# Expert weights in halves of a unit: one ring slot a transfer, one semaphore and one release each

## The chip, the cores and the metric

The kernel runs on one core of a Trainium2 chip. The metric is the time of one execution on the device, in microseconds (us); the median of a few runs is given. An execution has been profiled beside them.

Names used: PE is TensorE (PEld its weight loads), DVE VectorE, ACT ScalarE, POOL GpSimd, SP SyncE, which here only issues transfers and waits. SBUF is the memory on the core with 128 partitions, PSUM the accumulators of PE. 16 DMA engines serve all queues of the core, and every large transfer is spread over the 16.

## The reference, cut to what matters

One layer of a hybrid block on x (512 tokens x 2048, float32): sliding-window attention and a multi-scale pool, an output projection, cross-attention to 256 memory tokens, and then a mixture of 32 experts with the best 2 for each token. The change is in the last part:

```python
def hierarchical_moe(h, rg_w, rg_b, re_w, re_b, w_gate, w_up, w_down):
    ...
    xs = ht[slot_tok].reshape(n_blocks, MOE_BLOCK, D)

    def expert_block(args):
        xb, e = args
        return (jax.nn.silu(xb @ w_gate[e]) * (xb @ w_up[e])) @ w_down[e]

    ys = lax.map(expert_block, (xs, blk_expert)).reshape(P, D)
    ys = ys * slot_gate[:, None].astype(ys.dtype)
    out = jax.ops.segment_sum(ys, slot_tok, num_segments=T)
```

w_gate and w_up are 32 x 2048 x 512, w_down 32 x 512 x 2048, all float32: 12.6 MB an expert, some 400 MB in all, each used for at most 64 tokens at a time here.

## The kernel before

The first 700 us are the dense parts and the router. They end with a table (`table_ready`) of which tokens go to which expert. Then come 32 blocks of 64 token slots, block b being expert b. Blocks are done in pairs (`par` 0 and 1). If an expert had more than 64 tokens there would be further blocks; the count of these, `more`, is read from the table.

**Weights.** An expert is six units of 2 MB: u = 0 and 2 are the two halves of the rows of w_gate, u = 1 and 3 those of w_up, 4 and 5 those of w_down. A unit is 4096 floats in each of 128 partitions, one contiguous run of 16 KB in HBM for each partition. `weight_ring` has 12 slots of 2048 floats (`CHK`), so a unit takes two slots and the ring holds exactly one expert. SP loads unit u of expert b as soon as PE has used unit u of expert b - 1: it waits on the semaphore `used`, which PE raises once a unit, and issues one transfer, which raises `landed` of the unit's first slot by 16 when it has landed. The first three experts are special: expert 0's unit 3 lies in other buffers (`first_up`), so that expert 1's can be loaded early; expert 1's and 2's first half gates and some further halves are loaded by half a unit with semaphores of their own. Experts 30 and 31 (`LAST_UNITS`) have an order of their own in which w_down is loaded by halves of the columns and comes last.

**A block on PE** (`block_pe`). `gate_up` multiplies the 64 gathered token columns (`xsT`) with gate and up: two sweeps c = 0, 1, and in each, for kk = 0 to 7, one matmul with unit 2c (gate) and one with unit 2c + 1 (up). Gate and up are thus used side by side, and PE waits for both units at kk = 0 and releases both at kk = 7. Then `turn_gu` transposes, ACT and DVE form silu(gate) x up, and `down` multiplies with units 4 and 5, two k-tiles (f) each. In the first block of a pair PE also adds the pair before to the tokens (`spread_parts`, L2242, with DVE adding into `residual`), so that block has some 10 us of work more than the second.

**Tokens on POOL** (`pair_columns`). For each pair, POOL has the 128 token numbers in SBUF (`first_row`), reads them into registers and copies one column of 16 x 128 values for each (L713) into `xsT`. The numbers of the next pair are fetched from `ids_dram` by one DMA of 512 bytes while the second block of a pair is being copied.

The program is written with one instruction stream for each engine, all waits by hand; the loops over pairs are real loops (`Fori`) on each engine.

Of the kernel before, what the change touches and what calls it, by code (L numbers as in the profile page):

```python
# [19 lines left out]
ds = bass.ds  # L20
# [42 lines left out]
def hybrid_block(nc, x, mem, mix_norm_g, w_in, q_norm_g, k_norm_g, sink_logits, pool_w, pool_scale,  # L63
# [5 lines left out]
    with ExitStack() as ctx:  # L69
# [157 lines left out]
        half_gate_in = [sem("second_gate_half_in"), sem("third_gate_half_in")]  # L227
        first_used = sem("first_halves_used")
# [112 lines left out]
        pair_ids_in = sem("pair_ids_in")  # L341
# [9 lines left out]
        last_pieces_in = [sem("last_gate_piece_in"), sem("last_up_piece_in")]  # L351
# [108 lines left out]

        LAST_UNITS = [(e, u) for e in (NE - 2, NE - 1) for u in range(4)]
# [16 lines left out]
        def _(sp):  # L478
# [36 lines left out]
            sp.dma_start(second_gate, expert_unit(1, 0)[:, 0:CHK]).then_inc(half_gate_in[0], 16)  # L515
# [15 lines left out]
            def load_half(e, u, half):  # L531
                part = slice(half * CHK, (half + 1) * CHK)
                sp.dma_start(unit(u)[:, part], expert_unit(e, u)[:, part]).then_inc(landed[unit_slot(u)], 16)
# [14 lines left out]
            with sp.If(more < 1):  # L548
                for k, (e, u) in enumerate(LAST_UNITS):
                    s = unit_slot(k % 6)  # L550
                    sp.wait_ge(used, (NE - 2) * 6 + (UE - 6 + k + 1))
                    if u >= 4:
                        rows = KF if k < 11 else 2
                        cols = unit(k % 6).rearrange("p (f n) -> p f n", n=1024)
                        of_half = slice((u - 4) * 1024, (u - 3) * 1024)
                        sp.dma_start(cols[:, 0:rows, :], last_down_v[e, :, 0:rows, of_half]).then_inc(landed[s], 16)
                        if k == 11:
                            sp.dma_start(cols[:, 2:KF, :], last_down_v[e, :, 2:KF, of_half]).then_inc(last_rows_in, 16)
                    elif k not in (6, 7):
                        sp.dma_start(unit(k % 6), expert_unit(e, u)).then_inc(landed[s], 16)  # L560
                    elif k == 7:
                        for piece in range(2):
                            for side in range(2):
                                part = slice(piece * CHK, (piece + 1) * CHK)
                                sp.dma_start(unit(side)[:, part], expert_unit(e, 2 + side)[:, part]
                                             ).then_inc(landed[unit_slot(side)] if piece == 0 else last_pieces_in[side], 16)
# [15 lines left out]
        def _(pool):  # L582
# [145 lines left out]
            def load_ids(it):  # L728
                pool.dma_start(first_row[0:1, :], ids_dram[ds(it, 1), :]).then_inc(pair_ids_in, 16)

            def pair_columns(it):
                landed_ids = pool.to_reg(it * 16)
                pool.wait_ge(pair_ids_in, landed_ids)
                for par in range(2):
                    copy_columns(first_row[0:1, par * SLOTS:(par + 1) * SLOTS], par, 0, block_rows,
                                 free=pool.to_reg(it * 2 + par - 1), loaded=(lambda: load_ids(it + 1)) if par else None)

            load_ids(1)
# [9 lines left out]
        def _(act):  # L748
# [333 lines left out]
            def gate_act(b, units=4):  # L1082

                act.wait_ge(used, b * 6 + (UE + units))
# [7 lines left out]
            def down_act(b, par, high=y_hi, units=6):  # L1092
                act.wait_ge(used, b * 6 + (UE + units))
# [27 lines left out]
            with act.If(more < 1):  # L1121
                gate_act(NE - 2)
                gate_act(NE - 1, units=2)
# [637 lines left out]
        def _(pe):  # L1761
# [453 lines left out]
            def expert_landed(b, u):  # L2215
                s = unit_slot(u)
                if isinstance(b, int) and b in (1, 2) and u == 0:
                    pe.wait_ge(half_gate_in[b - 1], 16)
                if isinstance(b, int) and b == 0 and u == 3:
                    pe.wait_ge(first_up_in, 16 * 3)  # L2220
                else:
                    loads = 1
                    if u == 3:
                        loads -= 1
                    if u == 1 and not (isinstance(b, int) and b < 1):
                        loads += 1
# [36 lines left out]
            def gate_up(b, par, place=None, between=None):  # L2263
# [5 lines left out]
                for c in range(2):  # L2269
                    if c == 1 and between is not None:  # L2270
                        between()
                    for kk in range(8):
                        k = 8 * c + kk
                        for side in range(2):
# [4 lines left out]
                            if kk == 0:  # L2279
                                expert_landed(e, u)  # L2280
                            if place == 4 and c == 1 and kk == 4:
                                pe.wait_ge(last_pieces_in[side], 16)
                            ins = mm(ps[side * SLOTS:(side + 1) * SLOTS, 0, :], xsT[:, k, par * SLOTS:(par + 1) * SLOTS],  # L2283
                                     gate_up_weights(e, u, kk), start=(k == 0), stop=(k == KD - 1), skip_group_check=True)
                            if isinstance(b, int) and b == 0 and c == 0 and kk == 3:
                                ins.then_inc(first_used, 1)
                            if kk == 7:
# [8 lines left out]
            def down(b, place=None):  # L2296
                pe.wait_ge(act_ready, b + 1)
                wait_past(pe, y_dve, b * 2)
                for f in range(KF):
# [3 lines left out]
                    if f % 2 == 0:  # L2303
                        expert_landed(e, u)
# [6 lines left out]
                    if f % 2 == 1:  # L2311
                        ins.then_inc(used, 1)
# [19 lines left out]
            def last_blocks():  # L2332
# [28 lines left out]
                def last_down_of(d):  # L2361
# [4 lines left out]
                    for f in range(KF):  # L2366
                        if f == 0:
                            expert_landed(NE - 1, at)
# [80 lines left out]
```

## Time and profile before

| | |
|---|---|
| runs | 1703.46 us median of 3 (1702.97 to 1706.2) |
| profiled execution | 1699.97 us, span of its instructions 1698.2 us |
| PE busy | 1550.6 us (91%) |
| DVE, ACT, POOL busy | 604.2, 364.7, 451.5 us |
| moved by DMA | 472.66 MB, mean 278 GB/s |
| granted TensorE clock, mean | 0.976 |
| chain that ended last | PE 63%, DMA 26%, DVE 6% |

The page's part 2 cuts the span into 40 slices of 42.5 us and gives the busy share of each in tenths. A row of windows has the stretch, its length, the busy time of PE, PEld, DVE, ACT and POOL (with the number of instructions), the granted clock as a share of 2.4 GHz, the share of time that the 16 DMA engines were busy on average, and GB/s. A DMA queue's row has packets, MB and the time of the packets as a share of 16 engines' time; q1 carries the transfers that SP issues, q14 instructions. Shares slightly above 1 come from packets that straddle the edge of a window. A load's time to landing runs from its issue on SP to the last of its 16 semaphore steps. A row of the timeline or of the chain begins with its start and its length in us. L followed by a number is a line of the kernel.

### The profile page before, as it was taken

The page shows a single profiled execution, that of the slowest core. Times are in us where ns is not written, and L with a number is a line of the kernel's source. Part 1 is how long each engine was busy: PE and PEld are TensorE (multiplying, and loading weights), DVE is VectorE, ACT ScalarE, POOL GpSimd, SP SyncE. Part 2 cuts the span into 40 slices and gives each one's busy share as a digit, 9 for nine tenths or more (in the row PEclk, how much of TensorE's full clock was granted, in tenths as well). Part 3 has the DMA queues.
Part 4 walks back from the last instruction along what each step waited for, and adds up shares of the span by engine and source line. Part 5 has one row for each costly group of instructions (what it writes and reads, how often), then busy time and mean ns, then how long its engine had stood idle before and what let it go on. Part 6 is the DMA issues. An engine that isn't in the chain of part 4 may idle for free.

```text
span 1698.2 us, 25999 instructions
## 1 busy us (share of the span) xinstructions
PE 1550.6 (91%) x7036; PEld 857.2 (50%) x7036; DVE 604.2 (36%) x738; ACT 364.7 (21%) x695; POOL 451.5 (27%) x2197
## 2 busy tenths in 40 slices
PE   7999999999999999898988988888889988889897
PEld 7788777678886666533423323333323433333333
DVE  6655666542235334313303213212213312222224
ACT  6422333532222344211001001001001001001001
POOL 4560055310000000233233333223323333233220
PEclk9999999999999999999999999999999999999999
DMA  8333221542314025499999999999899999999996
GB/s 299 102 98 99 74 75 50 199 106 100 99 62 162 1 99 216 179 403 426 428 426 387 402 415 382 404 417 395 366 414 381 408 421 392 375 428 404 371 423 245
DMA packets 89099, 472.66 MB, mean 278 GB/s; under 512 B 5075, under 2 KB 43133, under 8 KB 62973
## 3 DMA queue, kind: packets, MB, share of 16 engines
q1 hardware_dynamic: 87944, 470.84, 69.1%
q0 software_dynamic: 912, 0.35, 0.4%
q8 instruction: 34, 0.56, 0.1%
q14 instruction: 109, 0.88, 0.1%
q10 hardware_dynamic: 100, 0.03, 0.0%
HBM read 466.99 MB, written 4.21 MB: 277 GB/s over the span
## 4 chain that ended last, share of the span: by engine, by line
PE 63%; DMA 26%; DVE 6%; ACT 2%; issue 2%; SPq 0%; DVEq 0%; POOL 0%; ACTq 0%
DMA weight_ring<-in_expert_w_up_dram 25%; PE ps L2283 19%; PE ps L1986 10%; PE ps L1860 10%; PE ps L2309 5%; PE ps L2242 4%; PE ps L2039 3%; DVE residual L1668 2%; PE ps L1822 1%; PE ps L2373 1%; DMA residual<-in_x_dram 1%; PE ps L2102 1%; ACT weight_ring L903 1%; PE ps L1915 1%; PE ps L2099 1%
## 5 line engine op out<-in xcount | busy, mean ns | idle before, releaser
L2283 PE MATMUL ps<-weight_ring,proj_buffer 128*64 128x512 f32 x2024 | 493.1, 619 | 69.3 <-DMA weight_ring<-in_expert_w_up_dram 63.6
L713 POOL COPY proj_buffer<-transposed_acts 128x16 f32 x1982 | 301.9, 212 | 559.8 <-issue 396.7
L2283 PEld LDWEIGHTS ps<-weight_ring,proj_buffer 128*64 128x64 f32 x2024 | 159.5, 142 | 388.7 <-issue 291.9
L1668 DVE TENSOR_TENSOR residual<-ps,residual 128x1024 f32<-128x1024 f32 x128 | 150.9, 1220 | 289.0 <-PE ps L2242 288.5
L2309 PE MATMUL ps<-weight_ring,proj_buffer 128*64 128x512 f32 x960 | 221.0, 614 | 19.5 <-DVE proj_buffer L1678 18.5
L1684 DVE SCALAR_TENSOR_TENSOR y_low<-ps,proj_buffer,y_high 64x1024 fp32r<-64x1024 f32 x60 | 77.0, 1283 | 243.6 <-ACT y_high L1096 242.7
L2309 PEld LDWEIGHTS ps<-weight_ring,proj_buffer 128*64 128x64 f32 x960 | 74.6, 141 | 148.4 <-issue 145.4
L1096 ACT ACTIVATE y_high<-ps,proj_buffer 64x1024 fp32r<-64x1024 f32 x60 | 66.6, 1109 | 296.7 <-PE ps L2309 295.9
L1085 ACT ACTIVATE proj_buffer<-ps 128x512 f32<-128x512 f32 x32 | 19.1, 598 | 485.7 <-PE ps L2283 485.7
L1860 PE MATMUL ps<-mix_high,w_in_high 128*128 128x512 f32 x288 | 117.3, 407 | 1.3 <-issue 1.3
L1860 PE MATMUL ps<-mix_high,w_in_low 128*128 128x512 f32 x288 | 112.3, 390 | 0.0
L1860 PE MATMUL ps<-normed_low,w_in_high 128*128 128x512 f32 x288 | 112.2, 390 | 0.0
L1986 PE MATMUL ps<-weight_high,mix_high 128*128 128x512 f32 x256 | 99.8, 390 | 1.0 <-issue 1.0
L1986 PE MATMUL ps<-weight_low,mix_high 128*128 128x512 f32 x256 | 99.6, 389 | 0.0
L2242 PE MATMUL ps<-y_high,spread 128*128 128x512 f32 x240 | 85.8, 439 | 9.3 <-DVE residual L1668 9.3
L1678 DVE TENSOR_TENSOR proj_buffer<-proj_buffer,ps 128x256 f32<-128x256 f32 x31 | 12.9, 416 | 198.0 <-ACT proj_buffer L1089 198.0
L699 POOL MEMSET memory_values<- 128x160 f32 x1 | 0.2, 232 | 282.6 <-PE ps L2084 282.6
L2242 PE MATMUL ps<-y_low,spread 128*128 128x512 f32 x240 | 75.1, 394 | 0.0
L1211 DVE TENSOR_TENSOR w_in_low<-weight_ring,w_in_high 128x1024 fp32r<-128x1024 f32 x36 | 48.1, 1337 | 69.5 <-ACT w_in_high L826 69.5
L2242 PEld LDWEIGHTS ps<-y_high,spread 128*128 128x128 f32 x240 | 37.0, 188 | 53.1 <-DVE residual L1668 37.1
L1374 DVE TENSOR_TENSOR weight_low<-weight_ring,weight_high 128x1024 fp32r<-128x1024 f32 x32 | 38.5, 1225 | 70.1 <-ACT weight_high L953 70.1
L1860 PEld LDWEIGHTS ps<-mix_high,w_in_high 128*128 128x128 f32 x288 | 54.1, 188 | 15.2 <-issue 3.9
(326 smaller groups left out, 1830.4 us busy)
## 6 DMA issues: line engine op xcount, KB each, us to landing
weight_ring<-in_expert_w_down_dram SPq DMA_DIRECT2D x63, 2048.0 KB, 18.4
weight_ring<-in_expert_w_up_dram SPq DMA_DIRECT2D x61, 2048.0 KB, 22.9
weight_ring<-in_expert_w_gate_dram SPq DMA_DIRECT2D x61, 2048.0 KB, 17.8
weight_ring<-in_w_in_dram SPq DMA_DIRECT2D x18, 1024.0 KB, 5.5
weight_ring<-in_w_out_dram SPq DMA_DIRECT2D x16, 1024.0 KB, 5.0
weight_ring<-in_xkv_w_dram SPq DMA_DIRECT2D x8, 1024.0 KB, 7.4
residual<-in_x_dram SPq DMA_DIRECT2D x8, 1024.0 KB, 12.5
weight_ring<-in_expert_w_gate_dram SPq DMA_DIRECT2D x5, 1024.0 KB, 11.8
```

The source lines that it names most:

```text
L713: ins = g.tensor_copy(xsT[:, :, par * SLOTS + at + j], H[:, :, ds(where[j], 1)].rearrange("p k n -> p (k n)"))
L1096: a.activation(high[par * SLOTS:(par + 1) * SLOTS, 2 * side:2 * side + 2, :], ps[rows, 4:6, :], ACT.Copy, scale=gate[rows, ds(b, 1)]).then ...
L1211: v.tensor_tensor(in_lo[:, half], raw, in_hi[:, half].bitcast(F32), ALU.subtract).then_inc(w_lo_ready, 1)
L1374: v.tensor_tensor(w_lo[:, (u + 2) % 4], raw, w_hi[:, (u + 2) % 4].bitcast(F32), ALU.subtract).then_inc(w_lo_ready, 1)
L1668: v.tensor_tensor(part, ps[:, bank:bank + 2, :].rearrange("p b n -> p (b n)"), part, ALU.add).then_inc(signal, 1)
L1684: v.scalar_tensor_tensor(out=low[par * SLOTS:(par + 1) * SLOTS, 2 * side:2 * side + 2, :], in0=ps[rows, 4:6, :], scalar=gate[rows, ds(b, 1 ...
L1860: ins = mm(ps[:, bank, :].rearrange("p (t n) -> p t n", n=P), w_[:, half, kk, :], h_, start=(k == 0 and part == 0), stop=(k == KD - 1 and ...
L1986: ins = mm(ps[:, 4 * (n % 2) + t, :], m_, w_[:, r, kk, :], start=(u % 8 == 0 and kk == 0 and part == 0), stop=(u % 8 == 7 and kk == 1 and ...
L2039: ins = mm(ps[:, 4 + t % 2, :], H[:, k, t * P:(t + 1) * P], w[:, kk, :], start=(k == 0), stop=(k == KD - 1))
L2242: ins = mm(ps[:, bank + n, :], onehot[:, t * P:(t + 1) * P], y[:, 2 * side + n, :], start=(start and y is high), stop=(stop and y is low))
L2283: ins = mm(ps[side * SLOTS:(side + 1) * SLOTS, 0, :], xsT[:, k, par * SLOTS:(par + 1) * SLOTS], gate_up_weights(e, u, kk), start=(k == 0), ...
L2309: ins = mm(ps[half, 4 + n % 2, :], act_t[:, f * SLOTS:(f + 1) * SLOTS], w[:, n * 512:(n + 1) * 512], start=(f == 0), stop=(f == KF - 1), s ...
```

## The change

Each unit is now two transfers of 1 MB, one ring slot each, each with the semaphore of its slot. The order of loading (`HALVES`) is that of use: gate's first half, up's first half, gate's second, up's second; then the same for c = 1; then unit 4 and 5 by k-tile. PE waits at kk = 0 and kk = 4 of each sweep and at each f of `down`, and raises `used` at the end of each half, 12 times an expert. Experts 0 to 2 and 30, 31 follow the same counting, and the semaphores for special halves go. On POOL, `load_ids` fetches 64 numbers of one block, and the next numbers of a block are fetched as soon as those of the same `par` have been read; each `par` has a semaphore of its own. ACT's waits on `used` are scaled from 6 to 12.

```diff
+        HALVES = [(2 * c + side, h) for c in range(2) for h in range(2) for side in range(2)] + [(u, h) for u in (4, 5) for h in range(2)]
@@ SP, first loads
-                sp.dma_start(unit(u), expert_unit(1 if u == 3 else 0, u)).then_inc(landed[unit_slot(u)], 16)
+                for h in range(2):
+                    load_half(1 if u == 3 else 0, u, h)
...
@@ SP, the loop and what is ahead of it
-            def load_units(e, b, which):
-                for u in which:
-                    sp.wait_ge(used, b * 6 + (UE - 6 + u + 1))
-                    sp.dma_start(unit(u), expert_unit(e, u)).then_inc(landed[unit_slot(u)], 16)
+            def load_half(e, u, h):
+                part = slice(h * CHK, (h + 1) * CHK)
+                sp.dma_start(unit(u)[:, part], expert_unit(e, u)[:, part]).then_inc(landed[unit_slot(u) + h], 16)
...
             def load_expert(e, b):
-                load_units(e, b, range(6))
+                for at, (u, h) in enumerate(HALVES):
+                    sp.wait_ge(used, (b - 1) * 12 + (UE + at + 1))
+                    load_half(e, u, h)
...
-            sp.wait_ge(first_used, 2)
-            load_half(1, 1, 0)
-            for u in range(2):
-                sp.wait_ge(used, UE + u + 1)
-                load_half(1, u, 1)
-            load_units(1, 1, (2, 4, 5))
-            sp.dma_start(unit(0)[:, 0:CHK], expert_unit(2, 0)[:, 0:CHK]).then_inc(half_gate_in[1], 16)
-            sp.wait_ge(used, 2 * 6 + (UE - 6 + 1))
-            load_half(2, 0, 1)
-            load_units(2, 2, range(1, 6))
+            load_halves(1, (1, 2, 3, 4, 6, 8, 9, 10, 11))
+            load_half(2, 0, 0)
+            load_halves(2, range(1, 12))
...
@@ POOL
-            def load_ids(it):
-                pool.dma_start(first_row[0:1, :], ids_dram[ds(it, 1), :]).then_inc(pair_ids_in, 16)
+            def load_ids(it, par):
+                part = slice(par * SLOTS, (par + 1) * SLOTS)
+                pool.dma_start(first_row[0:1, part], ids_dram[ds(it, 1), part]).then_inc(pair_ids_in[par], 16)
...
                 for par in range(2):
+                    landed_ids = pool.to_reg(it * 16)
+                    pool.wait_ge(pair_ids_in[par], landed_ids)
...
@@ PE, gate_up and down
-                            if kk == 0:
-                                expert_landed(e, u)
+                            if kk % 4 == 0:
+                                expert_landed(e, u, kk // 4)
...
-                            if kk == 7:
+                            if kk % 4 == 3:
                                 ins.then_inc(used, 1)
...
-                    if f % 2 == 0:
-                        expert_landed(e, u)
+                    expert_landed(e, u, f % 2)
...
-                    if f % 2 == 1:
-                        ins.then_inc(used, 1)
+                    ins.then_inc(used, 1)
```

For experts 30 and 31 the loads are cut in the same way (units 0 to 3 of both by halves); w_down by halves of the columns stays as it was.

## Rows read from the trace of the kernel before

**Rows 1.** Page, part 2 (40 slices), and windows of 740 to 1640 us.

```profile
DMA  8333221542314025499999999999899999999996
...
740.00:1640.00 900.00, 794.52 (x3342) 308.08 (x3342) 225.25 (x217) 92.85 (x116) 294.37 (x1903) 0.96 0.97 404
```

**Rows 2.** Waits of 740 to 1640 us: total, times, longest.

```profile
PE ps L2283 <- DMA weight_ring<-in_expert_w_up_dram: 63.2, 29, 4.2
```

**Rows 3.** Windows, one microsecond in which nearly all DMA engines are idle.

```profile
1027.00:1028.00 1.00, 1.00 (x8) 0.36 (x6) 0.50 (x1) 0.00 (x0) 0.00 (x0) 1.00 0.08 33
```

**Rows 4.** Timeline of SP's queue, 1015 to 1030 us.

```profile
1016.39 0.33 SPq L526 DMA_DIRECT2D weight_ring<-in_expert_w_up_dram  x1
...
1029.85 3.77 SPq L526 DMA_DIRECT2D weight_ring<-in_expert_w_down_dram  x2
```

**Rows 5.** Line L526, landing of the loads issued at 1016.39, 1040.29 and 1040.79 us.

```profile
DMA to landing us min/median/max: 23.2/23.2/23.2
...
DMA to landing us min/median/max: 14.9/14.9/14.9
...
DMA to landing us min/median/max: 19.3/19.3/19.3
```

**Rows 6.** Chain of waits, 1000 to 1050 us: start, length, what.

```profile
984.12 23.52 DMA weight_ring<-in_expert_w_up_dram
...
1047.66 22.84 DMA weight_ring<-in_expert_w_up_dram
```

**Rows 7.** DMA view: queue 14, issues of 746.3 to 1627.3 us; landing of the first (746.34).

```profile
q14 instruction: 88, 0.72, 0.2%
...
weight_ring<-in_expert_w_gate_dram SPq DMA_DIRECT2D x57, 2048.0 KB, 18.3
weight_ring<-in_expert_w_up_dram SPq DMA_DIRECT2D x57, 2048.0 KB, 23.2
weight_ring<-in_expert_w_down_dram SPq DMA_DIRECT2D x56, 2048.0 KB, 18.5
...
DMA to landing us min/median/max: 14.6/14.6/14.6
```

**Rows 8.** Page, parts 5 and 6: POOL's copies and its DMA.

```profile
L713 POOL COPY proj_buffer<-transposed_acts 128x16 f32 x1982 | 301.9, 212 | 559.8 <-issue 396.7
...
proj_buffer<-block_ids POOLq DMA_DIRECT2D x16, 0.5 KB, 5.5
```

**Rows 9.** DMA view of 1052 to 1060, 735 to 740 and 1645.2 to 1649.8 us.

```profile
q1 hardware_dynamic: 228, 3.44, 100.4%
...
q1 hardware_dynamic: 277, 2.16, 102.5%
...
q1 hardware_dynamic: 261, 1.91, 99.6%
```

**Rows 10.** Windows, SP's queue and chain of waits at the stage's start.

```profile
716.00:718.00 2.00, 1.17 (x6) 0.42 (x4) 0.00 (x0) 1.36 (x2) 0.53 (x2) 1.00 0.79 213
...
722.00:726.00 4.00, 4.00 (x20) 1.29 (x18) 0.00 (x0) 0.00 (x0) 0.00 (x0) 1.00 0.45 143
...
715.71 0.33 SPq L526 DMA_DIRECT2D weight_ring<-in_expert_w_gate_dram  x1
...
723.21 3.76 SPq L526 DMA_DIRECT2D weight_ring<-in_expert_w_down_dram  x2
...
709.44 7.09 PE ps L2283 x30
```

**Rows 11.** Chain of waits at the end; line L558, the last load.

```profile
1627.21 20.95 DMA weight_ring<-in_expert_w_up_dram
...
1679.33 3.61 PE ps L2373 x16
...
L558 SPq DMA_DIRECT2D weight_ring<-in_expert_w_down_dram x1: 471/471/471, 1659.3 to 1659.3; - x1
...
DMA to landing us min/median/max: 19.1/19.1/19.1
```

More of the change, by code:

```diff
@@ L226, in hybrid_block @@
         first_up_in = sem("first_up_in")
-        half_gate_in = [sem("second_gate_half_in"), sem("third_gate_half_in")]
-        first_used = sem("first_halves_used")
+        second_gate_in = sem("second_gate_half_in")
         mem_in = [sem("mem_in0"), sem("mem_in1")]
@@ L340, in hybrid_block @@
         ids_stored = sem("ids_stored")
-        pair_ids_in = sem("pair_ids_in")
+        pair_ids_in = [sem("first_of_pair_ids_in"), sem("second_of_pair_ids_in")]
         gu_copied = sem("gu_copied")
@@ L521, in _, with load_halves @@
                 at += n
[L523 to L526 removed]
+            def load_halves(b, which):
+                for at in which:
+                    sp.wait_ge(used, (b - 1) * 12 + (UE + at + 1))
+                    load_half(b, *HALVES[at])
             def load_expert(e, b):
[L529 to L544 removed]
+                for at, (u, h) in enumerate(HALVES):
+                    sp.wait_ge(used, (b - 1) * 12 + (UE + at + 1))
+                    load_half(e, u, h)
+            load_halves(1, (1, 2, 3, 4, 6, 8, 9, 10, 11))
+            load_half(2, 0, 0)
+            load_halves(2, range(1, 12))
             more = sp.value_load(meta[0:1, NOVER:NOVER + 1], min_val=0, max_val=NOVER)
@@ L548, in _ @@
             with sp.If(more < 1):
[L549 to L566, printed above, removed]
@@ new lines, in _ @@
+                load_halves(NE - 2, range(8))
+                for at in range(4):
+                    side, h = at % 2, at // 2
+                    sp.wait_ge(used, (NE - 3) * 12 + (UE + 8 + 2 * side + h + 1))
+                    part = slice(h * CHK, (h + 1) * CHK)
+                    sp.dma_start(unit(4 + side)[:, part], expert_unit(NE - 1, side)[:, part]).then_inc(landed[unit_slot(4 + side) + h], 16)
+                for at in range(4):
+                    side, h = at % 2, at // 2
+                    sp.wait_ge(used, (NE - 2) * 12 + (UE + at + 1))
+                    part = slice(h * CHK, (h + 1) * CHK)
+                    sp.dma_start(unit(side)[:, part], expert_unit(NE - 1, 2 + side)[:, part]).then_inc(landed[unit_slot(side) + h], 16)
@@ new lines, in _ @@
+                for d, (e, u) in enumerate(LAST_UNITS[8:]):
+                    at = 2 + d
+                    sp.wait_ge(used, (NE - 2) * 12 + (UE + (7, 8, 11, 12)[d]))
+                    rows = KF if d < 3 else 2
+                    cols = unit(at).rearrange("p (f n) -> p f n", n=1024)
+                    of_half = slice((u - 4) * 1024, (u - 3) * 1024)
+                    sp.dma_start(cols[:, 0:rows, :], last_down_v[e, :, 0:rows, of_half]).then_inc(landed[unit_slot(at)], 16)
+                    if d == 3:
+                        sp.dma_start(cols[:, 2:KF, :], last_down_v[e, :, 2:KF, of_half]).then_inc(last_rows_in, 16)
@@ L1080, in _, with gate_act @@
             a.activation(rq["et"], rq["dt"], ACT.Exp).then_inc(texp_done, 1)
-            def gate_act(b, units=4):
-                act.wait_ge(used, b * 6 + (UE + units))
+            def gate_act(b, halves=8):
+                act.wait_ge(used, b * 12 + (UE + halves))
                 a.activation(gu.rearrange("q (f p) -> q f p", p=P), ps[:, 0, :].rearrange("q (p f) -> q f p", f=KF),
@@ L1090, in gate_act, with down_act @@
                              ACT.Silu).then_inc(sil_ready, 1)
-            def down_act(b, par, high=y_hi, units=6):
-                act.wait_ge(used, b * 6 + (UE + units))
+            def down_act(b, par, high=y_hi):
+                act.wait_ge(used, b * 12 + (UE + 12))
                 for side in range(2):
@@ L1122, in _ @@
                 gate_act(NE - 2)
-                gate_act(NE - 1, units=2)
+                gate_act(NE - 1, halves=4)
                 for d, (e, u) in enumerate(LAST_UNITS[8:]):
@@ L2212, in _, with expert_landed @@
             ins.then_inc(gates_done, 1)
[L2215 to L2220, printed above, removed]
-                else:
[L2222 to L2226, printed above, removed]
+            def expert_landed(b, u, h):
+                s = unit_slot(u) + h
+                if isinstance(b, int) and b == 1 and u == 0 and h == 0:
+                    pe.wait_ge(second_gate_in, 16)
+                elif isinstance(b, int) and b == 0 and u == 3:
+                    if h == 0:
+                        pe.wait_ge(first_up_in, 16 * 3)
+                else:
+                    loads = 0 if u == 3 or (u == 0 and h == 0 and not (isinstance(b, int) and b < 2)) else 1
                     pe.wait_ge(landed[s], b * 16 + 16 * (early_loads[s] + loads))
@@ L2367, in last_down_of @@
                         if f == 0:
-                            expert_landed(NE - 1, at)
+                            expert_landed(NE - 1, at, 0)
                         if d == 3 and f == 2:
```

15 lines of the change are left out of this document (5 added, 10 removed).

## The prediction

> **What bounds the kernel now.** I read the page's 40 slices first, then the granted clock. The last 23 slices are the expert stage, and there the DMA digit is 9 in all but one and the last [rows 1]. From 740 to 1640 us the 16 DMA engines are busy 0.97 of the time while PE is busy 794.5 of 900 us with the clock at 0.96 [rows 1], so this stretch of more than half the span is a transfer stage, with PE having 105 us to spare. 0.97 leaves 0.03 x 900 = 27 us in which DMA engines idle, and the list of waits shows PE idle 63.2 us for weights [rows 2]. Both look like what a finer grain repairs. Whether it does depends on which of them sets the pace, so I looked into one idle moment.
>
> From 1027 to 1028 the transfers run at 33 GB/s with a share of 0.08 [rows 3]. 0.08 x 16 = 1.3: about one engine still works, 15 have nothing. The last unit issued before that went out at 1016.39 [rows 4], and it landed 23.2 us later [rows 5], at 1039.6. So 15 engines had delivered their parts of it at 1027 and one was 12 us late. A landing needs all 16, so the late engine sets every landing. Is it ever idle? When SP issues the next unit at 1029.85 [rows 4] the late engine has 1039.6 - 1029.9 = 10 us of older work. The chain of waits says the same from PE's side: it goes from SP's issue at 984.12 over 23.5 us of DMA to PE, and again from 1047.66 over 22.8 us [rows 6]; these two landings, 1007.64 and 1070.50, are 12 units (two experts) apart, 62.9 us, or 5.24 us a unit.
>
> What should a unit cost? The loads issued at 1040.3 and 1040.8 land after 14.9 and 19.3 us [rows 5], so 4.9 us apart. Over the whole stage: 57 + 57 + 56 = 170 units are issued from 746.3 to 1627.2; the first lands at 746.3 + 14.6 = 760.9 and the last at 1627.2 + 21.0 = 1648.2 [rows 7, 11], thus 887.3 us for 169 units, 5.25 each. 169 x (5.25 - 4.90) = 59 us are extra. Then 27 us of idle engines and 63 us of idle PE are consequences, and earlier releases only lengthen the queue in front of an engine that is busy anyway.
>
> **The change, part by part.**
>
> *Half-size transfers, +15.3 us.* The bytes stay. A row of a unit was 16 KB contiguous in each partition, a row of a half is 8 KB, so there are twice as many packets and completions. Three saturated stretches give the rate, bytes by share and time: nearly all 16 KB packets, 3.44 MB / (8 us x 1.004) = 428 GB/s; packets of 7.8 KB on average, 2.16 / (5 x 1.025) = 421; of 7.3 KB, 1.91 / (4.6 x 0.996) = 417 [rows 9]. A unit of 2.097 MB is then 4.90, 4.98 and 5.03 us. The second mixes in some 16 KB, the third 4 KB, so I take +0.09 us a unit between +0.075 and +0.13: 170 x 0.09 = 15.3 (12.8 to 22.1). The Trainium skill, "DMA: Bandwidth & Descriptors", section "Bandwidth", advises at least 1 MiB a transfer and gives 6.15 us for 1 MB; with its 2 us fixed cost a transfer, a unit in two halves would cost 2 us more, or 340 us in all. The trace disagrees: 2 MB queued behind 2 MB already land 4.9 us apart, with no room for a fixed cost.
>
> *Fetches beside smaller packets, -4 us.* A fetch costs 0.67; a 16 KB packet takes 4.90/8 = 0.61, so 8 KB itself is 0.31 and the other 0.36 is the engine's data stream starting again. No row shows a fetch beside 8 KB packets. If the restart is unchanged, nothing; if it halves with the packet, -0.18 x 88 = -16. I take a small part, -0.045 each.
>
> *Start of the expert stage, -2.5 us.* After the table the late engine has two gaps: 716 to 718 runs at 213 GB/s and 722 to 726 at 143 [rows 10]. Against 428, that is 1.0 + 2.7 = 3.7 us of lost transfer. They exist because expert 1's unit 2 waits until expert 0's whole pair of units is used (issue 715.71) and unit 4 until half of down is done (issue 723.21). PE starts that pair of units at 709.44 and works 7.1 us [rows 10], so the first half is free about 3.5 us sooner; down's first quarter is free 1.8 us sooner. Both gaps nearly close; -2.5 (-3.7 to -1).
>
> *Tail, -0.5 us.* The chain leaves the last landing that PE waits for at 1648.2 and is PE work until 1679.33, where the last 16 down matmuls start, 3.6 us [rows 11]. The last transfer lands at 1659.3 + 19.1 = 1678.4 [rows 11], only 0.9 us before them. Starting expert 31 by halves lets PE run ahead, but these matmuls can't start before that landing: at most -0.9.
>
> *PE's waits and releases, 0.* Twelve waits an expert for six. The wait at the fifth k-tile holds back only the rest of the same pair of units and, behind it, ScalarE's copy and SP's refill; the loads are issued in the order in which PE releases, so no issue stands behind a later one. PE's idle time is cut into shorter pieces of the same sum, because the landings keep their pace. Without that cover (PE as bound) they would cost 24 register operations a pair, under 1 us.
>
> *SP, 0.* Twelve more issues a pair at 0.33 us each [rows 4] on a queue that waits for releases most of the time and stays 10 us ahead of the late engine.
>
> *Token numbers by block, +1 us.* 15 more small POOL DMAs (the page has 16 of 0.5 KB, 5.5 us to landing [rows 8]). Each is fetched a pair ahead, so POOL's second wait finds it landed; POOL delays no expert in steady state. Their packets pass the late engine: from 0 to a restart each, 15 x 0.36 = 5.4; I take 1, since nearly all of the 59 us is already used up by fetches.
>
> Sum: 15.3 - 4 - 2.5 - 0.5 + 1 = +9.3. The profiled execution took 1699.97 (span 1698.2 and 1.8 around it); it would take 1709.3. The median of the runs is 3.5 above it; with it, 1703.46 + 9.3 = **1712.8**.
>
> **Rivals.** *Ring turnaround is the bound (faster).* If landings were late because SP's issues were late, halves would fill the idle DMA time: -27 - 3 + 15.3 = -15, 1689. For it: the idle gap at 1027 does end with an issue at 1029.85. Against it: the late engine has 10 us queued there; it decides only if that queue runs empty. 0.08.
>
> *Packets cost nothing.* 8 KB at the rate of 16 KB leaves the start and tail: -3 to -7, 1700 or so; this is also where it ends if the grain changes nothing that counts. Against it: both rates of small packets lie lower. 0.09, half of it within 0.2%.
>
> *POOL's loop fetches one block more a pair.* The change adds a DMA issue, a wait and their address operations to each pass of POOL's loop. If these cross one more 8 KB block, 15 x 0.67 = +10 on top: 1723. It decides if queue 14 shows 7 packets a pair for 6. 0.08. The Trainium skill, "Runtime: NRT & Kernel Launch", section "Instruction fetch mechanics", says that most engines hold 512 instructions, PE 2048, and refill in sequence; by that, PE's longer loop still fits and POOL's doesn't before or after. The trace agrees in that fetches go on through the whole loop.
>
> *The forecast as above*, 0.75: its own range from its terms 1705 to 1721.
>
> **Numbers.** 0.2% of 1703 is 3.4 us, about what a measurement can tell from no change. Slower by more: 0.9 of the forecast (0.68) and the POOL case (0.08), 0.76. Within: 0.07 + 0.05 = 0.12. Faster: 0.08 + 0.04 = 0.12. The range leaves out most of the turnaround case below and little above: 1702 to 1722.
>
> **What would show it.** Right: landings of one semaphore pair 12 units apart go from 62.9 to about 64; queue 14 keeps its 88 x 62.9 / 887 = 6.2 packets a pair of experts; the GB/s of full slices falls from 428 to near 421 while the 33 GB/s gaps get rarer or shorter; SP's issues come earlier and their time to landing grows; 722 to 726 is full; POOL and PE have the same busy time. Wrong: 12 units in 60 us or less (then the late engine wasn't one, or the fetches became cheap), or small packets at 428.

## The result, and the profile after

The changed kernel took 1715.97 us, median of 4 runs (1713.99 to 1717.14), beside 1703.71 us for the kernel before on the same chip: ratio 1.0068, 95% interval 1.0051 to 1.0086. In us that is +11.6 (+8.7 to +14.7), slower. The forecast was 1712.8, +9.3. The profiled execution took 1713.99 us, 14.0 more than that of before.

The page's part 2 first, then windows of the transfer stage, of its start, and of one idle microsecond (they answer to [rows 1, 3, 10]; the columns are the same).

```profile
DMA  8333221542233025599999999999999999999995
GB/s 296 111 87 98 74 75 52 195 106 99 98 108 114 1 99 222 183 416 420 420 421 421 402 421 388 381 415 383 386 410 374 404 401 397 384 397 405 384 390 205
```

```profile
740.00:1640.00 900.00, 788.63 (x3322) 300.12 (x3318) 222.53 (x215) 92.85 (x116) 296.34 (x1894) 0.98 0.98 402
703.00:706.00 3.00, 3.00 (x9) 0.71 (x7) 0.00 (x0) 1.92 (x17) 0.00 (x0) 0.50 0.92 309
716.00:718.00 2.00, 2.00 (x14) 0.56 (x8) 0.00 (x0) 0.00 (x0) 1.65 (x5) 1.00 0.98 414
722.00:726.00 4.00, 4.00 (x14) 1.12 (x12) 0.00 (x0) 0.00 (x0) 0.00 (x0) 0.66 0.50 207
1028.00:1029.00 1.00, 1.00 (x6) 0.29 (x4) 0.69 (x1) 0.00 (x0) 0.00 (x0) 1.00 0.10 41
```

The fullest slices move 420 to 421 GB/s. The stage has a share of 0.98 and yet 402 GB/s for 404: the engines are busier and move less. The idle microsecond is still there, at 1028 for 1027. The packet records of the traces say how often one engine works alone: in 760 to 1600 us exactly one DMA packet is in flight for 16.9 us in the kernel before and 18.5 us in the changed one, and there is no moment without any in either.

Next the chain of waits of 1000 to 1100 us (answers to [rows 6]), the wait for weights in 740 to 1640 us ([rows 2]), and the DMA view of the time in which loads are issued, 749.9 to 1633.8 us ([rows 7]), with the landing of the first of these loads.

```profile
986.47 27.39 DMA weight_ring<-in_expert_w_up_dram
1017.58 28.87 DMA weight_ring<-in_expert_w_up_dram
1050.17 27.67 DMA weight_ring<-in_expert_w_up_dram
```

```profile
PE ps L2279 <- DMA weight_ring<-in_expert_w_up_dram: 69.2, 51, 2.2
```

```profile
q14 instruction: 86, 0.70, 0.2%
...
weight_ring<-in_expert_w_gate_dram SPq DMA_DIRECT2D x114, 1024.0 KB, 25.5
weight_ring<-in_expert_w_up_dram SPq DMA_DIRECT2D x114, 1024.0 KB, 27.4
weight_ring<-in_expert_w_down_dram SPq DMA_DIRECT2D x111, 1024.0 KB, 22.1
```

```profile
DMA to landing us min/median/max: 13.9/13.9/13.9
```

Two landings of the same half one pair of experts apart are 986.47 + 27.39 = 1013.86 and 1050.17 + 27.67 = 1077.84: 63.98 us, before 62.86. SP issues earlier and the load lies longer in the queue: median 25.5 us for gate where it was 18.3. Of 339 halves the first is issued at 750.0 and lands at 763.9; the last lands at 1662.7, where the chain has this row:

```profile
1662.67 0.04 issue
```

So 338 halves, or 169 units, take 898.8 us, where 169 units took 887.3 [rows 7]: **+11.5 us in the steady stage**, and that is the loss.

### The profile page after: what moved, and what is told of

Its sections match the earlier page's. It is cut to its first block, busy times and chain, and to the rows that moved or that the text cites. A ratio compares the mean times of both kernels' runs of the same rounds, so it can differ in the third digit from the quotient of the medians.

```text
span 1712.3 us, 26682 instructions
## 1 busy us (share of the span) xinstructions
PE 1554.5 (91%) x7036; PEld 851.4 (50%) x7036; DVE 602.5 (35%) x738; ACT 364.7 (21%) x695; POOL 458.3 (27%) x2213
## 4 chain that ended last, share of the span: by engine, by line
PE 48%; DMA 36%; DVE 5%; POOLq 3%; issue 3%; POOL 2%; ACT 2%; SPq 0%; DVEq 0%; ACTq 0%
DMA weight_ring<-in_expert_w_up_dram 33%; PE ps L2279 11%; PE ps L1987 10%; PE ps L1861 10%; PE ps L2040 3%; POOLq L704 3%; PE ps L2302 2%; PE ps L2240 2%; POOL proj_buffer L711 2%; DVE residual L1669 1%; DMA weight_ring<-in_expert_w_down_dram 1%; PE ps L1823 1%; DMA residual<-in_x_dram 1%; PE ps L2103 1%; ACT weight_ring L904 1%
## 5 line engine op out<-in xcount | busy, mean ns | idle before, releaser
L2279 PEld LDWEIGHTS ps<-weight_ring,proj_buffer 128*64 128x64 f32 x2024 | 160.1, 139 | 408.1 <-issue 263.5
L2302 PE MATMUL ps<-weight_ring,proj_buffer 128*64 128x512 f32 x960 | 220.9, 614 | 19.3 <-DVE proj_buffer L1679 18.3
L2302 PEld LDWEIGHTS ps<-weight_ring,proj_buffer 128*64 128x64 f32 x960 | 69.7, 141 | 153.0 <-issue 150.0
L2240 PE MATMUL ps<-y_high,spread 128*128 128x512 f32 x240 | 86.0, 439 | 9.2 <-DVE residual L1669 9.2
L728 POOL DMA_DIRECT2D proj_buffer<-block_ids x32 | 15.6, 487 | 265.4 <-issue 265.4
L2240 PE MATMUL ps<-y_low,spread 128*128 128x512 f32 x240 | 75.0, 393 | 0.0
L2240 PEld LDWEIGHTS ps<-y_high,spread 128*128 128x128 f32 x240 | 37.0, 188 | 52.9 <-DVE residual L1669 36.8
```

The costliest lines, as they stand in the source:

```text
L2240: ins = mm(ps[:, bank + n, :], onehot[:, t * P:(t + 1) * P], y[:, 2 * side + n, :], start=(start and y is high), stop=(stop and y is low))
L2302: ins = mm(ps[half, 4 + n % 2, :], act_t[:, f * SLOTS:(f + 1) * SLOTS], w[:, n * 512:(n + 1) * 512], start=(f == 0), stop=(f == KF - 1), s ...
```

## The experiments

All times are medians beside runs of the kernel before on the same chip. Where a ratio is given, it is to these, with its 95% interval.

### What in the change costs: grain of the waits, or size of the rows

**e1_coarse.** The changed kernel, but in the loop over experts SP waits for whole units again and PE waits at kk = 0 and at even f for both halves. The transfers stay at 1 MB.

```diff
 def load_expert(e, b):
-    for at, (u, h) in enumerate(HALVES):
-        sp.wait_ge(used, (b - 1) * 12 + (UE + at + 1))
-        load_half(e, u, h)
+    for u in range(6):
+        sp.wait_ge(used, (b - 1) * 12 + (UE + (4, 4, 8, 8, 10, 12)[u]))
+        for h in range(2):
+            load_half(e, u, h)
```

> The changed kernel with the coarse grain of before in the loops over experts 3 to 29: still two transfers of 1 MB for a unit, but SP issues both when the whole unit is used, and PE waits for both before its first use. If one late DMA engine sets the pace and only the packets cost (theory), nothing is gained or lost by the waits: 1716 us within 3. If the twelve waits and releases an expert are the cost, it falls back to 1704. If turnaround of the ring is the bound, later releases make it slower than the changed kernel by 5 us or more.

Measured: 1712.74 us, ratio 1.0057 (1.0044 to 1.0071). Without the finer waits and releases the loss is the same: they neither earn nor cost anything that shows. What is left of the change in the loop is the 8 KB row, the doubled number of transfers and the token numbers.

**e4_pair_ids.** The changed kernel, with the numbers of both blocks fetched by one DMA again.

```diff
-part = slice(par * SLOTS, (par + 1) * SLOTS)
-pool.dma_start(first_row[0:1, part], ids_dram[ds(it, 1), part]).then_inc(pair_ids_in[par], 16)
+pool.dma_start(first_row[0:1, :], ids_dram[ds(it, 1), :]).then_inc(pair_ids_in[0], 16)
```

> The changed kernel with the token numbers fetched for a pair by one DMA, as before. Theory: they cost nothing, 1716 within 2. Rival (the small transfers or POOL's extra wait cost something): 2 to 5 us faster than the changed kernel.

Measured: 1714.2 us, ratio 1.0064 (1.0047 to 1.0082). The 16 extra DMAs (32 on the page of the changed kernel, 16 on that of before) cost nothing that can be seen.

**e12_ends_only.** e1 with each unit of experts 3 to 29 loaded by one 2 MB transfer; halves stay for experts 0 to 2, 30 and 31, token numbers by block.

```diff
 def load_expert(e, b):
     for u in range(6):
         sp.wait_ge(used, (b - 1) * 12 + (UE + (4, 4, 8, 8, 10, 12)[u]))
-        for h in range(2):
-            load_half(e, u, h)
+        sp.dma_start(unit(u), expert_unit(e, u)).then_inc(landed[unit_slot(u)], 16)
```

> The changed kernel with experts 3 to 29 loaded in whole units again, 2 MB each, released and awaited by the pair or the unit as before; halves stay for experts 0 to 2, 30 and 31, and the token numbers go by block. 27 of 32 experts thus have 16 KB rows again. Theory (each unit pays 0.076 us for its 8 KB rows and nothing else in the steady part is worth anything): 162 units give back 12.3 us, so 1703 + 11.6 - 12.3 = 1702, and the stage's start, which the halves shorten by at most 3.7 us if the clock is at 1.00, brings it to 1700 to 1703. Rival (the count of transfers at the ends, or the token numbers by block, is what costs): 1706 or more.

Measured: 1702.86 us, ratio 1.0001 (0.9989 to 1.0014). Against e1, this edit (with the counts of `landed` that follow from it) gives back 0.0056 of the time, 9.5 us: the loss lies in cutting the units of the loop. The halves at the ends are worth nothing that shows.

**e7_short_rows.** Is it the size of the row, or the number of transfers? Each unit of the loop is loaded as two 1 MB transfers cut by partitions, 64 rows of 16 KB each. It stands on e3 below (GpSimd's loop without the check of the token numbers, 1643 us).

```diff
-sp.dma_start(unit(u), expert_unit(e, u)).then_inc(landed[unit_slot(u)], 16)
+sp.dma_start(unit(u)[0:64, :], expert_unit(e, u)[0:64, :]).then_inc(landed[unit_slot(u)], 16)
+sp.dma_start(unit(u)[64:128, :], expert_unit(e, u)[64:128, :]).then_inc(landed[unit_slot(u) + 1], 16)
```

> The kernel before with GpSimd's shorter loop (1643 us), and in the loop over experts 3 to 29 each unit loaded as two transfers of 1 MB again, but cut by partitions: 64 rows of 16 KB each, not 128 rows of 8 KB. Both are issued at the same release. Theory (the price of the change is that of smaller packets, 0.075 us a unit): 1641 to 1646, with q1's packets in 760 to 1600 near 25000 and 428 GB/s. Rival (the price is that of twice as many transfers and their completions): as much as the halves cost beside the shorter loop, 12 us, thus 1653 to 1656 and 422 GB/s. Third case: 64 rows are spread unevenly over the 16 engines, and it is slower than either.

Measured: 2290.63 us, median of runs of 2253.99 to 2400.92, ratio 1.3284 (1.3236 to 1.3333). None of the expected amounts: the cut by partitions ruins the transfer. The DMA view of this kernel, 760 to 1600 us:

```profile
DMA packets 15718, 203.08 MB, mean 242 GB/s; under 512 B 3324, under 2 KB 3324, under 8 KB 3324
...
q1 hardware_dynamic: 15459, 203.03, 100.7%
```

The engines are busy all the time and move 242 GB/s. Rows of 16 KB, every engine taking part, and each row takes 428 / 242 = 1.8 times as long: a transfer over 64 partitions is slow, though the next one over the other 64 is queued behind it. Uneven spreading, the third case, is not it either: no engine has idle time. So this run does not answer its question.

The packet records of e3 and e2 (the next two kernels), 760 to 1600 us, bear on it. The median packet of 16 KB took 0.613 us, that of 8 KB 0.313, which is 0.0065 more than half. A unit is 16 packets of 8 KB on each engine, so this makes 0.10 us a unit. The loss is 0.07; the records overlap somewhat, as the shares of 100.6% and 101.3% below show. The packet of 4 bytes that each further transfer adds on each engine took 0.009. A price for each transfer would leave the median packet as it was, so the traces speak for the size of the row, but no run has changed one without the other.

### The late engine

**e3_before_short and e2_after_short.** If the late engine is late by GpSimd's instruction fetches, a shorter loop on GpSimd frees it. `values_load_multi_w_load_instructions` compares each token number with 0 and 511; this comparison is left out. In the kernel before (e3) and in the changed one (e2):

```diff
-tokens[:, at:at + n], engines=(mybir.EngineType.Pool,), min_val=0, max_val=S - 1)
+tokens[:, at:at + n], engines=(mybir.EngineType.Pool,), min_val=0, max_val=S - 1,
+skip_runtime_bounds_check_because="token numbers of the kernel's own table, 0 to S - 1")
```

> The same edit on the kernel before. Theory: up to 88 x 0.66 = 58 us less, 1646; with the ring's turnaround then coming into its own (coarse releases, idle DMA engines) some of it is not seen, 1646 to 1660. Against the changed kernel with the same edit it tells what the finer grain is worth once no engine is late: 13 us dearer packets against the idle time that it fills. Rival (fetches don't matter): 1704.

> The changed kernel without the bounds check of each token number on POOL (128 instructions fewer in a pass of its loop, the copies stay). If POOL's instruction fetches hold up one DMA engine (theory), and a loop of some 400 instructions stays in its buffer, the 87 fetches of the expert stage go: up to 87 x 0.66 = 57 us less, 1659 to 1668, and 12 units fall from 63.8 to about 60 us. If the late engine is late for another reason, 1716 stays, since POOL is not on the path.

Measured: e3 1642.98 us, ratio 0.9647 (0.963 to 0.9664); e2 1655.15 us, 0.9714 (0.9699 to 0.9729). 60 us gone. Windows of the stage and the DMA view of 760 to 1600 us, e3 first:

```profile
740.00:1600.00 860.00, 790.97 (x3418) 320.49 (x3415) 227.94 (x221) 93.83 (x118) 290.89 (x1871) 0.98 1.01 428
```

```profile
q1 hardware_dynamic: 25029, 359.50, 100.6%
...
q14 instruction: 2, 0.02, 0.0%
```

and e2:

```profile
740.00:1600.00 860.00, 778.80 (x3382) 299.28 (x3378) 225.93 (x218) 93.76 (x118) 295.43 (x1885) 0.99 1.01 422
```

```profile
q1 hardware_dynamic: 48620, 354.08, 101.3%
```

Queue 14 has 2 packets where the kernel before has 83 in the same 840 us:

```profile
q14 instruction: 83, 0.68, 0.2%
```

All 16 engines are now full to the end at 428 GB/s, or 422 with halves. The two differ by 12.2 us with no late engine in either, the same amount as with it. A unit is 2.097 / 428 = 4.90 us, and 2.097 / 422 = 4.97: 0.07 times 170 is 12 us. And with every engine saturated, the finer grain has no idle time to win.

But the edit does two things: it also takes work off GpSimd. Each pass drops 128 register operations of 147 ns and 128 checks of 18 ns, as the instructions of line 706 in 1009.5 to 1069.1 us of the kernel before show:

```profile
L706 POOLq FUSED_REGOPS  x128: 147/147/157, 1021.5 to 1068.2; - x128
L706 POOLq SEQ_ASSERT  x128: 18/18/28, 1021.7 to 1068.4; - x128
```

That is 21 us a pass. GpSimd's pass in that stretch was 1069.12 - 1009.55 = 59.6 us from one fetch of token numbers to the next, not far below the 62.9 of a pair. It had no wait for another engine in that pass, so this is its own time. Three more kernels separate the two.

**e6_before_pad.** The kernel before with 128 waits on a value long passed in each pass.

```diff
 with pool.Fori(...) as it:
+    for _ in range(128):
+        pool.wait_ge(consts, 2)
     for par in range(2):
```

> The kernel before, with 128 more instructions in each pass of GpSimd's loop over pairs: waits on a semaphore that is long past the value, so they hold nothing up. Theory (each 8 KB instruction fetch costs the one late engine 0.67 us): 1 to 2 more fetches a pass, so queue 14 shows 7.2 to 8.2 a pair of experts for 6.2 and the time is 14 x 0.67 = 9.4 us (one) to 19 us (two) above the kernel before, 1712 to 1722. Rival (fetches are harmless, and the time saved by the shorter loop came from GpSimd's fewer instructions): GpSimd waits in each pass anyway, so within 0.2% of 1703.

Measured: 1738.06 us, ratio 1.0202 (1.0188 to 1.0216); above every theory. The timeline of GpSimd, the waits of 740 to 1640 us, and the added instructions in one pass:

```profile
1032.11 0.48 POOL L729 DMA_DIRECT2D proj_buffer<-block_ids  x1 [8.88 <-issue]
...
1096.79 0.48 POOL L729 DMA_DIRECT2D proj_buffer<-block_ids  x1 [8.91 <-issue]
```

```profile
PE ps L2285 <- POOL proj_buffer L713: 107.6, 14, 10.0
```

```profile
L735 POOLq EVENT_SEMAPHORE  x64: 42/43/43, 1041.3 to 1046.7; - x64
```

The waits had been merged by two into 64 instructions, too few for a further fetch: queue 14 has 6 packets in this pass, as in one before. But GpSimd's pass grew from 59.6 to 64.7 us, past the 62.9 of the weights, and TensorE waits for its columns in each of 14 pairs. The experiment meant as a dose of fetches was one of GpSimd's time. It shows that this engine had some 3 us a pair to spare, and that it is not the bound of the kernel before. The packet records agree: here, in 760 to 1600 us, no packet at all is in flight for 11.9 us, and before there was always one.

**e9_short_pad96 and e10_short_pad128.** The dose again, where GpSimd has room: e3 with 192 and 256 such waits, 96 and 128 instructions.

```diff
 with pool.Fori(...) as it:
+    for _ in range(192):     # e10: 256
+        pool.wait_ge(consts, 2)
```

> The kernel before with GpSimd's shorter loop (some 400 instructions a pass, 1643 us), with 192 waits on a long passed value added in each pass; they become 96 instructions, so the pass has some 494. In the first padded kernel such an instruction cost 0.083 us, so GpSimd gets 8 us a pass busier, of the 30 that the shorter loop had saved it. Theory (what costs time is the instruction fetches on one DMA engine, and they need a loop of over 512 instructions): queue 14 stays near zero in 760 to 1600, 1642 to 1645 us. Rival 1 (each fetch is caused by instructions passed, at any length of loop): 4 or so fetches a pass, 1643 + 14 x 4 x 0.67 = 1680. Rival 2 (what the shorter loop gave was GpSimd's time): a little is given back, at most 8 of the 30 us a pass.

> The same with 256 waits, 128 instructions, so the pass has some 526 again, as many as in the kernel before, while GpSimd's pass is still some 20 us shorter than there. Theory: the fetches are back, 6 a pair on one engine, and with them the late engine: 1643 + 88 x 0.67 = 1702 us, queue 14 over 75 in 760 to 1600. Rival 2 (GpSimd's time was the bound and not the fetches): GpSimd has 2.7 us a pass more than in the kernel with 96, so 1643 to 1646 whatever queue 14 shows.

Measured: 1694.44 us, ratio 0.9941 (0.9922 to 0.9961), and 1694.98 us, 0.9953 (0.9934 to 0.9972). Queue 14 in 760 to 1600 us, first e9, then e10:

```profile
q14 instruction: 67, 0.55, 0.2%
```

```profile
q14 instruction: 68, 0.56, 0.2%
```

and GpSimd's longest wait in e9, 740 to 1640 us:

```profile
POOL proj_buffer L714 <- ACT proj_buffer L1088: 555.8, 28, 22.7
```

GpSimd stands idle 556 us of 900, 20 us before every block: its time bounds nothing here. Still some 51 us of the 60 are lost again, and they come with the fetches, 5 a pass. Doses 2, 67, 68, 83 in this window go with 1643.0, 1694.4, 1695.0 and 1702.3 to 1703.8 us. From 2 to 67 that is 51.5 / 65 = 0.79 us a fetch within the window. Over the whole execution the pages list 21 packets on queue 14 for e3, 92 for e9 and 109 for the kernel before: 51.5 / 71 = 0.73 us a fetch up to e9, 59.8 / 88 = 0.68 up to the kernel before, but only 0.46 for the last 17. The prediction had 0.67.

The packet records of the kernel before show the same price on the engine itself. A fetch takes 0.31 us. After 72 of the 83 in 760 to 1600 us a weight packet begins within 0.015 us of the fetch's end and takes longer than the usual 0.61, by 0.35 in the median: 0.66 together. They also show that it is one engine. Where such a pair is followed by another fetch within 5.6 us, the time in between is a whole number of packets of 0.611 us, to within 0.02 of one, in 26 of 26 cases; fetches on engines of different phase would not fit like that.

My threshold was wrong: I had put it at 512 instructions a pass. The trace lists 523 a pass in the kernel before, 267 in e3, 363 in e9 and 395 in e10, and 363 is already too long. e10's 1702 us with 6 fetches a pass were missed as well: 1695 with 5.

### The start of the stage

**e5_after_busy and e8_short_busy.** TensorE runs filler matmuls (`keep_busy`) until the first columns are there. In the changed kernel's profile it then stood idle and started expert 0 slowly. PE's timeline, 690 to 712 us (the bracket is the idle time ahead and what ended it):

```profile
693.12 4.73 PE L1768 MATMUL ps<-identity,ones 128*128 128x128 f32 x40
701.68 10.47 PE L2279 MATMUL ps<-weight_ring,proj_buffer 128*64 128x512 f32 x33 [3.82 <-POOL proj_buffer L711]
```

After 3.8 idle us the granted clock is 0.50 in 703 to 706, so TensorE runs at 1.2 of 2.4 GHz, and the 33 matmuls listed take 10.5 us. e5 is the changed kernel, e8 the one of e3, both with:

```diff
-keep_busy(20)
+keep_busy(36)
 block_pe(0, 0, None)
```

> The changed kernel with 36 instead of 20 filler matmuls ahead of expert 0. The start was forecast to gain 2.5 us and lost 2.3 in the profiled execution, in which TensorE stood idle for 3.8 us after its filler matmuls and then ran expert 0's first gate and up at granted clock 0.50. Theory (the start was lost to this clock, a matter of when the idle time fell, and not to the halves): with the idle time filled, 703 to 712 runs at clock 1.00, first gate-up takes 7.9 us for 10.5, and the stretch 703 to 740 moves 14 MB for 12.7; the time is 1 to 3 us below the changed kernel, about 1713 to 1715. Rival (the halves themselves delay the start): no change of the clock's window, or the clock at 1.00 and still under 13 MB in 703 to 740. If the fillers run at half clock instead, they take up to 16 us and the time is 3 to 6 us above it.

> The best version in sight: the kernel before (2 MB transfers) with GpSimd's shorter loop, 1643 us, and 36 filler matmuls for 20 ahead of expert 0. In that kernel's profile TensorE ran 700 to 703 at granted clock 0.50. If the clock theory holds, 1 to 3 us less, 1640 to 1642; if the fillers hold up expert 0, up to 4 us more.

Measured: e5 1712.8 us, ratio 1.0054 (1.004 to 1.0068); e8 1641.97 us, 0.9642 (0.9628 to 0.9655). e5's timeline, the start of expert 0 in the kernel before and in e1, and the window of 703 to 740 us of e5, of the changed kernel, of the kernel before and of e1, one after the other:

```profile
692.09 8.30 PE L1768 MATMUL ps<-identity,ones 128*128 128x128 f32 x72
700.67 7.94 PE L2279 MATMUL ps<-weight_ring,proj_buffer 128*64 128x512 f32 x34 [0.28 <-POOL proj_buffer L711]
```

```profile
701.09 7.94 PE L2283 MATMUL ps<-weight_ring,proj_buffer 128*64 128x512 f32 x34 [1.34 <-POOL proj_buffer L713]
```

```profile
701.87 7.94 PE L2283 MATMUL ps<-weight_ring,proj_buffer 128*64 128x512 f32 x34 [1.30 <-POOL proj_buffer L712]
```

```profile
703.00:740.00 37.00, 34.17 (x156) 11.00 (x152) 2.99 (x3) 8.25 (x34) 11.72 (x71) 1.00 0.97 392
```

```profile
703.00:740.00 37.00, 34.62 (x146) 10.94 (x144) 2.98 (x3) 7.92 (x33) 11.79 (x71) 0.89 0.91 343
```

```profile
703.00:740.00 37.00, 34.25 (x158) 11.14 (x153) 2.98 (x3) 7.93 (x33) 11.30 (x70) 1.00 0.93 374
```

```profile
703.00:740.00 37.00, 34.64 (x158) 11.42 (x156) 2.98 (x3) 7.93 (x33) 11.80 (x71) 1.00 0.97 383
```

With the idle time filled the clock stays at 1.00, and the halves then do at the start what they should: 37 us at 392 GB/s for 374 is 0.67 MB more, 1.6 us of transfer, of which 0.4 comes from e5's expert 0 starting 0.4 us earlier. At 343 they are 1.15 MB behind, 2.7 us. e1, which has the same halves up to expert 2 and only 20 fillers, happened to run this stretch at 1.00: it moved 383 GB/s although its expert 0 started 0.8 us later than before, which comes to the same gain, 0.8 + 0.8 us. So the halves are worth 1.2 to 1.6 us at full clock. In the medians neither step is larger than the intervals (1.0054 beside 1.0068, 0.9642 beside 0.9647); the profiles show it, the times do not prove it.

**e11_ends_short.** e12 with GpSimd's shorter loop: the best of everything in hand, with both edits shown above.

> The same with GpSimd's shorter loop, the version that should be best: halves only at the start and the end, whole units between, no instruction fetches. The kernel before with the shorter loop took 1643 us; without the late engine the gaps at 716 to 718 and 722 to 726 are lost on all engines there (139 and 66 GB/s). If halves close them, 1638 to 1642; if the start gives nothing, 1643 to 1645; slower than 1646 if the halves cost something at the ends.

Measured: 1642.35 us, ratio 0.965 (0.9634 to 0.9666). The same as e3 and e8. Of all that was tried, the one edit of e3 carries the whole gain.

## Why the prediction was right

**The bound, right.** One DMA engine, late by instruction fetches, set the pace of the landings. Taking the fetches away while the transfers stayed (e3) gave 60 us where 59 had been counted as extra; bringing them back with GpSimd idle (e9, e10) took 51 of them again. The rival in which the ring's turnaround is the bound falls with e1: same transfers, coarse or fine releases, same time.

**Smaller rows, +15.3 forecast, 12 measured.** e12 against e1, only this edit on 162 units, gives 9.5 us, 0.06 a unit; e2 against e3 gives 12.2, 0.07 a unit, with 422 for 428 GB/s. So this term lies just below its bounds (0.075 to 0.13 a unit, 12.8 to 22.1 us), near where the window with almost only 8 KB packets had put it, at 421; I had moved up to 0.09 for a row that mixed in some 4 KB. That it is the row's size and not the number of transfers no run shows (e7); the median packets of e3 and e2 speak for it. The Trainium skill, "DMA: Bandwidth & Descriptors", section "Anatomy of one DMA — SWDGE (gpsimd) path", gives about 2 us of fixed cost for a transfer issued by GpSimd. For these transfers of SP the runs differ: 170 more of them cost 12 us, 0.07 each, so behind a full queue no such cost shows.

**Fetches beside smaller packets, -4 forecast, about 0.** The loss beside a late engine (11.6 us) and without one (12.2) is the same, so a fetch costs as much beside 8 KB rows as beside 16 KB. The packet records agree: after a fetch the next packet is longer by 0.35 us with either size, so the restart does not halve with the packet. The low bound of -16 is excluded. This error and the one before nearly cancel, which is luck: 15.3 - 4 = 11.3 beside some 12.

**Start, -2.5 forecast.** The mechanism was there (716 to 718 at 414 GB/s for 213) but 722 to 726 reached only 207 GB/s, with the clock at 0.66, and in the profiled execution the start lost instead: the first landing of the steady stage came at 763.9 for 760.9, 3.0 us later. The cause is TensorE's clock, which fell in 3.8 idle us; at full clock (e5, e1) the start gains 1.2 to 1.6. I had not asked whether the stretch ahead of the stage is the same in each execution. In e12, with the halves only at the ends, nothing of it shows in the median; its profiled execution, too, had the clock at 0.50 in 703 to 706, so the gain of a start at full clock remains unproved in the times.

**Tail, -0.5, nothing seen.** The last load of the changed kernel in SP's timeline, its time to landing, and the last 16 down matmuls in the chain of waits:

```profile
1674.17 2.29 SPq L564 DMA_DIRECT2D weight_ring<-in_expert_w_down_dram  x1
```

```profile
DMA to landing us min/median/max: 18.5/18.5/18.5
```

```profile
1693.40 3.61 PE ps L2365 x16
```

It lands at 1692.7, and the matmuls start 0.7 us later, where it was 0.9 [rows 11]. The bound of at most -0.9 held.

**Waits, SP and token numbers, 0, 0 and +1: nothing seen** (e1, e4). The rival of one more fetch a pair did not come: 86 packets on queue 14 in the time in which loads are issued, and the kernel before has 86 there too (its 88 [rows 7] are those of 760.9 to 1648.2, the time of the landings; the changed kernel has 87 there).

**The sum.** +9.3 was forecast and some 12 came: the rows 3.3 less, the fetches 4 more, the start 2.5 more, tail and token numbers together 0.5 less. The bound and the one large term were right, and the closeness of the total owes something to errors of opposite sign. The range said to follow from the terms, 1705 to 1721, does not: with every term at its low bound, -16 for the fetches among them, they give 1696, and 1730 at the high ones.

**What I had said would show it.** 12 units in 64.0 us, 421 GB/s, 6 fetches a pair, earlier issues and longer landings are all as forecast. Two signs were wrong. 722 to 726 was not full: 207 GB/s, and 346 in e5 at full clock. And the idle gaps did not become rarer or shorter [rows 3]. In PE's timeline of the changed kernel the reason can be read: between two uses of weights it adds the pair before to the tokens (L2240) for 10 us, in which it releases nothing, whatever the grain.

```profile
1013.90 3.65 PE L2279 MATMUL ps<-weight_ring,proj_buffer 128*64 128x512 f32 x14 [1.31 <-DMA weight_ring<-in_expert_w_up_dram]
1017.48 0.73 PE L2240 MATMUL ps<-y_high,spread 128*128 128x512 f32 x2
...
1027.35 4.94 PE L2302 MATMUL ps<-weight_ring,proj_buffer 128*64 128x512 f32 x22
```

## What to carry to other kernels

Where the mean DMA share is 0.97 but one engine is never idle, finer transfers and earlier releases won nothing here: take the landing of one load and ask whether all 16 engines ended together. If one lags, look for what it carries alone before touching the transfers; here a small edit to GpSimd's loop was worth 60 us, while the finer grain cost 12. With nothing but bandwidth left, 2 MB transfers with 16 KB rows were faster than 1 MB with 8 KB (428 for 422 GB/s). And an experiment that adds instructions must count how many were really issued and whose time they take.

## What the runs showed of the hardware

- The instruction fetches of GpSimd's loop fall on one DMA engine, 8 KB each, and cost it 0.66 us each: 0.31 for the packet itself and 0.35 by which the next weight packet is longer, be it of 16 or 8 KB. Where loads need all 16 engines, the whole kernel lost 0.7 us for each (e3, e9).
- GpSimd's loop refetches 6 blocks a pass at 523 instructions listed, 5 at 395 and at 363, and none at 267. The Trainium skill, "Runtime: NRT & Kernel Launch", section "Instruction fetch mechanics", gives 512 instructions for most engines; by the instructions that the trace lists, the point lies lower, between 267 and 363.
- 1 MB transfers over 64 partitions with 16 KB rows ran at 242 GB/s with all engines busy (e7); over 128 partitions with 8 KB rows they ran at 422 (e2).
- 3.8 us of idle TensorE ahead of a stage were followed by granted clock 0.50 for its first 3 us and more. With 0.28 us idle (e5), 1.34 (the kernel before) and 1.30 (e1) the stage ran at 1.00.
